# Expert rows u and v of one pick in a single 16 KB gather, each pick weighted and summed as it comes, with query and filter products reshaped beside it

### What is the reference?

```python
def peer(h, wq, subkeys, U, V):            # 8 heads, 16 picks each, 128 x 128 experts
    q = (hf @ wq).reshape(T, PEER_HEADS, PEER_QDIM)
    s1 = einsum('thd,kd->thk', q1, subkeys[0]); s2 = einsum('thd,kd->thk', q2, subkeys[1])
    v1, i1 = top_k(s1, 16); v2, i2 = top_k(s2, 16)
    sc, ci = top_k(all sums v1 + v2, 16)
    e = i1[ci // 16] * 128 + i2[ci % 16]
    g = softmax(sc)
    a = einsum('tkd,td->tk', U[e], h)      # 128 picks for each token
    w = g * gelu(a)
    return einsum('tk,tkd->td', w, V[e])
```

### What was edited?

- The table is one: row e holds the u row and the v row of expert e, 16 KB. One gather brings both for a pick, 60 times 2 MB. Four early slots (one in `x1`, three in `work`) and three later ones (`v`, two in `w_out`); the first two pairs wait only for the picks, the next two for chunk 1, the later slots for chunks 2 and 3, and every reuse for the sum of the pair before.
- The last four picks are gathered apart: four u rows ahead of pair 56, four v rows at the end, of which the last in quarters, as before.
- VectorE goes dot n, sum n-1, dot n+1, ...; picks 1 to 3 stand behind dots 5, 21 and 37, gates are normalised one tile at a time. ScalarE computes each weight apart (gelu, then times the gate) and copies the scores of chunks 1 to 3 ahead of weights 1, 4 and 6; `keep_rows` and the start of the sums come right behind the scores of chunk 0.
- Pick 0 gives the rows of its first 8 picks before it looks for the next 8.
- `rows` uses the split parts in fp32r: `parts` holds high, low and a copy of `hT`, and a product takes two neighbouring ones as its 128 columns, so both halves come at once; two products for each of 16 tiles.
- TensorE gets products of ones that keep it busy: 30 behind the second hidden layer, twice 3 around the turning of the first queries. The bias product comes ahead of the taps. The low part of the filter weights has 128 rows instead of 64.

```diff
@@ opening_tasks, opening_stage
-    tasks = [("hidden", 0)] + stats(0) + [("w3", 0), ("w3", 1), ("hidden", 1), ("hidden_parts", 0)]
+    tasks = [("hidden", 0)] + stats(0) + [("w3", 0), ("w3", 1), ("hidden", 1), ("hidden_parts", 0), ("bias", 0)]
...
+                        pe.wait_ge(constants_landed, 48)
+                        keep_clock(pe, turn_ps, consts["ones"], 30)
...
-                    pe.matmul(out, hidden_parts[0:NFILT, tokens(t)], w3_lo[:, u % 2, :, :].rearrange("p d c -> p (d c)"),
+                    pe.matmul(out, hidden_parts[:, tokens(t)], w3_lo[:, u % 2, :, :].rearrange("p d c -> p (d c)"),
@@ SecondNorm
+        act.activation(self.parts[:, :, 2, :], self.hT[:, :, :], ACT.Copy).then_inc(self.swapped, 1)
...
-                pe.transpose(out[0:OWN, :], self.hT[:, k, :], self.consts["ident"][:, :])
-                mm = pe.matmul(out[OWN:P, :], self.hT[:, k, :], self.consts["ident"][:, :], start=True, stop=True)
+                for y in range(2):
+                    mm = pe.matmul(out, self.parts[:, k, y:y + 2, :].rearrange("p h t -> p (h t)"), self.ident[:, :],
+                                   start=y == 0, stop=y == 1)
@@ Routing.tensor, behind chunk 0 and behind its turned queries
+            if g == 0:
+                keep_clock(pe, acc[:, 1, :], self.consts["ones"], 3)
@@ Routing.pick
+        if g == 0:
+            link(last)
+            dve.wait_ge(self.landed, 32)
+            self.expert_rows(dve, link, g, slice(0, 8))
+            self.next8(dve, link, *pairs)
+            self.expert_rows(dve, link, g, slice(8, 16))
@@ Experts
+    PAIRS = PICKS - 4
+    LATE = PAIRS - 4
...
+    def slot_free(self, pool, n):
+
+        before = [m for m in range(n) if self.slot(m) == self.slot(n)]
+        if before:
+            pool.wait_ge(self.summed, before[-1] + 1)
+        elif self.slot(n) >= len(self.early):
+            pool.wait_ge(self.routing.used, 3 if self.slot(n) == len(self.early) else 4)
+        elif n >= 2:
             pool.wait_ge(self.routing.used, 2)
...
+        pool.indirect_dma_start(self.place(n).rearrange("p x c -> p (x c)"), None, a["peer_uv"],
+                                bass.IndirectOffsetOnAxis(self.routing.picks[:, n:n + 1], 0)
+                                ).then_inc(self.landed[self.slot(n)], 16)
...
+    def weight(self, act, n):
+        act.wait_ge(self.dotted, self.n_dots(n))
+        act.activation(self.weights[:, n:n + 1], self.dots[:, n:n + 1], ACT.Gelu).then_inc(self.gelued, 1)
+        act.wait_ge(self.routing.gated, n // TOPK + 1)
+        act.wait_ge(self.gelued, n + 1)
+        act.activation(self.weights[:, n:n + 1], self.weights[:, n:n + 1], ACT.Identity,
+                       scale=self.routing.gates[:, n:n + 1]).then_inc(self.weighted, 1)
...
+        dve.scalar_tensor_tensor(sums, self.place(n)[:, 1, :], self.weights[:, n:n + 1], sums, ALU.mult, ALU.add
+                                 ).then_inc(self.summed, 1)
@@ scalar block
+            routing.scalar(act, 0)
+            second.keep_rows(act)
             experts.begin_sums(act)
...
+            routing.exponentials(act, 0)
+            tiles = {1: 1, 4: 2, 6: 3}
...
+            for n in range(Experts.PAIRS):
+                if n == Experts.LATE:
+                    experts.last_gelu(act)
+                if n in tiles:
+                    routing.scalar(act, tiles[n])
+                experts.weight(act, n)
@@ vector block
+            for n in range(Experts.LATE):
+                experts.dot(dve, n)
+                if n >= 1:
+                    experts.add(dve, n - 1)
+                g = (n + 11) // TOPK
+                if n >= 5 and n % TOPK == 5 and g < Routing.NH:
+                    routing.pick(dve, link, g)
@@ layouts
+        "peer_uv": np.concatenate([i["peer_u"][0], i["peer_v"][0]], 1), "ln2_g": i["ln2_g"][0], "ln2_b": i["ln2_b"][0],
```

More of the change, by code:

```diff
@@ L1730 @@
-class Experts:
-    LAST = 2 * PICKS
-    ONE_SUM = LAST - 5
-    ON_TENSOR = (LAST - 4, LAST - 2)
-    AFTER_WQ = 5
-    def __init__(self, s, late, small, ring, acc, h1, routing, consts):
-        self.ring, self.acc, self.h1, self.routing, self.consts = ring, acc, h1, routing, consts
-        self.out = late.sb("expert_sums", [P, 2, D])
+        link(dve.tensor_reduce(self.rows[:, :, at], same[:, :, at, :], AX_X, ALU.add))
+        picks = self.picks[:, g * TOPK + at.start:g * TOPK + at.stop]
@@ L1746, in __init__ @@
+class Experts:
+    PAIRS = PICKS - 4
+    ONE_SUM = PAIRS - 1
+    ON_TENSOR = (PICKS - 4, PICKS - 2)
+    FIRST = 4
+    LATE = PAIRS - 4
+    def __init__(self, s, late, sums, small, early, later, last_u, acc, h1, routing, consts):
+        self.early, self.later, self.last_u = early, later, last_u
+        self.acc, self.h1, self.routing, self.consts = acc, h1, routing, consts
         self.X = late.sb("last_rows", [P, D // 2])
@@ L1748, in __init__ @@
         self.bias = late.sb("norm2_bias", [P, D // 2])
+        self.out = sums.sb("expert_sums", [P, 2, D])
         self.dots = small.sb("expert_dots", [P, PICKS])
@@ L1779, in __init__, with slot @@
         self.ready = s.sem("norm2_ready")
-    def place(self, n):
-        return self.ring[n % len(self.ring)]
-    def dve_sums(self, n):
-        return n - sum(n > m for m in self.ON_TENSOR)
-    def gather(self, pool, a, n):
-        if n >= len(self.ring):
-            before = n - len(self.ring)
-            assert before not in self.ON_TENSOR
-            pool.wait_ge(self.used, self.dve_sums(before) + 1)
-        elif n == self.AFTER_WQ:
-            pool.wait_ge(self.routing.used, 2)
-        table, k = (a["peer_u"], n) if n < PICKS else (a["peer_v"], n - PICKS)
-        if n < PICKS and n % TOPK == 0:
-            pool.wait_ge(self.routing.picked, n // TOPK + 1)
-        if n < self.LAST - 1:
-            pool.indirect_dma_start(self.place(n)[:, :], None, table,
-                                    bass.IndirectOffsetOnAxis(self.routing.picks[:, k:k + 1], 0)
-                                    ).then_inc(self.landed[n % len(self.ring)], 16)
-            return
-        pool.wait_ge(self.last_split, 1)
-        quarters = table.rearrange("e (q c) -> (e q) c", q=4)
+    def slot(self, n):
+        n_early, n_late = len(self.early), len(self.later)
+        if n < 2 * n_early:
+            return n % n_early
+        return n_early + (n - 2 * n_early) % (n_early + n_late) if (n - 2 * n_early) % (n_early + n_late) < n_late \
+            else (n - 2 * n_early) % (n_early + n_late) - n_late
@@ new lines, in place, with uses @@
+    def place(self, n):
+        at = self.slot(n)
+        return self.early[at] if at < len(self.early) else self.later[at - len(self.early)]
+    def uses(self, n):
+        return sum(self.slot(m) == self.slot(n) for m in range(n + 1))
+    def slot_free(self, pool, n):
[5 more added lines that the diff above has]
+        elif n >= 2:
+            pool.wait_ge(self.routing.used, 2)
@@ new lines, in last_v, with gather_last_u @@
+    def last_v(self, x):
+        return self.place(self.PAIRS + x // 2)[:, x % 2, :]
+    def gather_last_u(self, pool, a):
+        rows = a["peer_uv"].rearrange("e (x c) -> (e x) c", x=2)
+        pool.wait_ge(self.last_split, 1)
+        pool.wait_ge(self.routing.used, 4)
+        for x in range(4):
+            pool.indirect_dma_start(self.last_u[x], None, rows, bass.IndirectOffsetOnAxis(self.last_picks[:, 0, x:x + 1], 0)
+                                    ).then_inc(self.u_landed[x], 16)
@@ L2151, in _ @@
             routing.split_low(pool, 0)
-            for n in range(Experts.LAST):
-                experts.gather(pool, a, n)
+            for n in range(Experts.PAIRS):
+                if n == Experts.LATE:
+                    experts.gather_last_u(pool, a)
+                experts.gather_pair(pool, a, n)
+            experts.gather_last_v(pool, a)
 def build(nc, a):
```

310 lines of the change are left out of this document (182 added, 128 removed).

### Where does the old version spend its time?

How to read it: one execution, slowest core, us unless ns; L and a number is a source line. 1 busy time by engine, 2 the same in 40 slices (tenths; PEclk the granted TensorE clock), 3 DMA queues, 4 the chain that set the end, 5 groups by cost and what they waited for, 6 DMA issues and landing times.

```text
span 1028.2 us, 9238 instructions; the slowest of 8 cores (1010.0 to 1028.2 us)
## 1 busy us (share of the span) xinstructions
PE 633.3 (62%) x2646; PEld 457.9 (45%) x2646; DVE 685.9 (67%) x946; ACT 246.8 (24%) x384; POOL 406.5 (40%) x241
## 2 busy tenths in 40 slices
PE   2999989999999999999998998500000000000014
PEld 0577779888787777778863643100000000000001
DVE  4777655455545556549765656969898787777774
ACT  1576625424343444320012110210101100000000
POOL 2355540000000000027543015665858669677780
PEclk9988888899999999999999969855555555555556
DMA  8446337635445435549346487999999999999995
GB/s 248 97 142 165 128 115 230 198 124 164 135 152 150 130 109 186 202 162 312 123 156 234 169 310 256 321 343 341 335 345 329 343 339 341 338 331 343 337 344 156
DMA packets 49605, 238.51 MB, mean 232 GB/s; under 512 B 6409, under 2 KB 11849, under 8 KB 29588
## 3 DMA queue, kind: packets, MB, share of 16 engines
q0 software_dynamic: 18608, 134.23, 38.3%
q1 hardware_dynamic: 30948, 103.70, 31.4%
HBM read 227.95 MB, written 9.96 MB: 231 GB/s over the span
## 4 chain that ended last, share of the span: by engine, by line
DMA 20%; PE 13%; DVE 8%; issue 8%; POOL 7%; DVEq 0%; ACT 0%; POOLq 0%; ACTq 0%
DMA expert_rows_x<-peer_v,picks 5%; DMA expert_rows_idft<-peer_v,picks 5%; DMA wq_in_work<-peer_u,picks 5%; POOL expert_rows_w_out L1799 3%; PE mixing_acc L1249 3%; DMA expert_rows_w_out<-peer_v,picks 2%; PE mixing_acc L1260 2%; DMA expert_rows<-peer_u,picks 2%; PE mixing_acc L1413 2%; POOL expert_rows L1799 1%; POOL expert_rows_x L1799 1%; PE mixing_acc L1613 1%; PE mixing_acc L1353 1%; POOL wq_in_work L1799 1%; DVE products L1288 1%
## 5 line engine op out<-in xcount | busy, mean ns | idle before, releaser
L244 PE MATMUL mixing_acc<-ones_sb 128*128 128x128 f32 x48 | 6.9, 304 | 339.1 <-DVE expert_sums L1856 339.1
L244 PEld LDWEIGHTS mixing_acc<-ones_sb 128*128 128x128 f32 x48 | 6.5, 214 | 340.0 <-issue 340.0
L1307 POOL TENSOR_TENSOR products<-products,imaginary_part 128x512 f32<-128x512 f32 x15 | 19.1, 1275 | 332.8 <-DVE products L1288 332.8
L887 PE MATMUL in_acc<-h0T_split,in_w_split 128*128 128x512 f32 (+1 forms) x320 | 123.5, 386 | 4.5 <-DVE in_w_split L146 3.5
L888 PE MATMUL in_acc<-h0T_split,in_w_split 128*128 128x512 f32 (+1 forms) x320 | 123.1, 385 | 0.0
L889 PE MATMUL in_acc<-h0T_split,in_w_split 128*128 128x512 f32 (+1 forms) x320 | 123.0, 384 | 0.0
L146 DVE TENSOR_TENSOR in_w_split<-raw_weights,in_w_split 128x1024 fp32r<-128x1024 f32 x86 | 101.5, 1221 | 30.6 <-ACT in_w_split L140 30.4
L140 ACT ACTIVATE in_w_split<-raw_weights 128x1024 fp32r<-128x1024 f32 x88 | 89.0, 1052 | 23.2 <-DMA raw_weights<-w_in 20.0
L518 PE MATMUL filter_spectrum_acc<-taps_sum_difference,filter_dft 128*128 128x256 f32 x256 | 72.9, 440 | 1.3 <-DVE spectrum_piece L618 0.7
L887 PEld LDWEIGHTS in_acc<-h0T_split,in_w_split 128*128 128x128 f32 x320 | 63.3, 198 | 16.7 <-issue 5.9
L888 PEld LDWEIGHTS in_acc<-h0T_split,in_w_split 128*128 128x128 f32 x320 | 63.4, 198 | 10.4
(11 more groups left out here) (321 smaller groups left out, 1488.9 us busy)
## 6 DMA issues: line engine op xcount, KB each, us to landing
raw_weights<-w_in SPq DMA_DIRECT2D x88, 512.0 KB, 5.3
spectra<-spectrum_piece SPq DMA_DIRECT2D x16, 512.0 KB, 3.4
filter_spectrum<-spectra SPq DMA_DIRECT2D x16, 512.0 KB, 4.5
h<-x SPq DMA_DIRECT2D x4, 1024.0 KB, 12.2
w_out_rows<-w_out SPq DMA_DIRECT2D x4, 1024.0 KB, 7.2
wq_in_Y<-peer_wq SPq DMA_DIRECT2D x4, 1024.0 KB, 7.9
wq_in_w_out<-peer_wq SPq DMA_DIRECT2D x4, 1024.0 KB, 8.9
w_pairs<-f_w SPq DMA_DIRECT2D x8, 256.0 KB, 7.5
```

What stands on the lines that cost most here:

```text
L887: pe.matmul(out, hi, xs[:, 0, k, 0:cols], start=k == 0, stop=False)
```

### What were the times without the change?

| | |
|---|---|
| three runs, median (lowest to highest) | 1045.68 us (1038.42 to 1063.82) |
| profiled execution, time | 1029.78 us |
| its span, slowest core (all cores 1010.0 to 1028.2) | 1028.2 us |
| TensorE, VectorE, ScalarE, GpSimd busy | 62%, 67%, 24%, 40% of the span |
| DMA | 238.5 MB, of which 134.2 MB by GpSimd's queue |

### What was predicted before the run?

The expert stage was taken as a byte stream bound by shared memory at 339 GB/s. Opening 1.5, first gather 2.7, hole 0 (core 1) or 5.5 (core 0), bytes 4: span down 10.6 us, median 1035 us, range 1014 to 1050.

### What happened to the run time?

The edit saved 1.0% of the run time.

The changed kernel takes 1029.4 us (median of four, 1028.0 to 1032.3) where the kernel before took 1043.8 (median of four, 1038.4 to 1063.8). Predicted were 1035 us and no difference of 2%. The medians lie 14.4 us apart. Executions in which the cores of one die ran at a lower clock than the others are left out of the ratio and of the times that follow. The ratio is 0.990 with a 95% interval of 0.985 to 0.995, a gain of about 10 us (5 to 15). The sum of the prediction was 10.6.

A forecast was written before the change was run, and what follows sets the result against it.

The forecast's parts named there:

- The sum of the prediction: Whole kernel: core 1 gains 8.2 us, core 0 13.7; core 1 becomes slowest, so the span falls 10.6 us.
- Bound: Expert stage: a stream of bytes at 339 GB/s, held by memory bandwidth the cores share, not by the engines.
- Rate: Expert stage gathers: half as many, twice as long descriptors save 1%, 4 us; bounds 0 and 61 us.
- First gather: Pick 0: turning the first eight picks into rows before searching the next eight starts gathers 2.7 us earlier, every core.
- The hole: Expert stage start: idle DMA before the query slots open closes, saving 5.5 us on core 0, 0 on core 1.
- my two bounds: Turning of query rows on TensorE: the new `rows` would take 1.9 to 3.7 us; 3.7 taken.
- Rival 1: Expert stage: 16 KB rows go at 352 GB/s instead of 339; span falls 22 us, median 1023; chance 0.22.
- ScalarE's order, slots, tail: Expert stage: slot reuse makes no bubble, delayed scores stay hidden with 9 us to spare, tail unchanged: 0.
- Opening: Filter taps at the start: warming and moving the bias product save 1.5 us; bounds +4.5 to -4 us.
- Taps with 128 rows have the same columns: 0: Opening: low tap products on 128 instead of 64 rows change the time by 0.
- Which core ends last: End of the profiled span: core 1 becomes slowest, falling from 1025.8 to 1017.6 us.
- My scaling of the profile to the median: Whole time: median 1.5% above the profiled run as before, so 1019.2 us profiled gives 1035 us.

The follow-up runs named there:

- run 1: Changed kernel with each pair fetched by two gathers of 8 KB rows from separate u and v tables; 1033.5 to 1038.5 us.
- run 8: Changed kernel with each pair fetched by two gathers of 8 KB rows out of the one table; 1036.0 and 1038.0 us.
- run 4: Kernel before with the opening alone (bias earlier, keep_clock(30), low products with 128 rows); 1042.1 and 1039.2 us.
- run 2: Changed kernel with the old fp32 `rows` back and both keep_clock(3) left out; median 1037.9 us.
- run 3: Changed kernel with the opening undone (bias later, no keep_clock(30), low tap products with 64 rows); 1034.5 and 1033.5 us.
- run 9: Changed kernel without keep_clock(30) and with the low tap products on 64 rows again; 1011.3 to 1013.5 us.
- run 12: Changed kernel without keep_clock(30), repeated on the chip of run 9; 1007.9 to 1009.7 us without the lower clock, ratio 0.984.
- run 6: Changed kernel without keep_clock(30) alone; 1024.9 us (1022.9 to 1026.4).
- run 5: Changed kernel as it is, repeated as a control on another chip beside the kernel before; 1030.7 us, ratio 0.980.
- run 7: Changed kernel with keep_clock(18) in place of keep_clock(30); 1027.4 and 1025.2 us.

### Why the prediction came out as it did

The time lay 6 us from the forecast and the difference stayed under 2%, as forecast. Part of that was luck: two errors in the opening lie against each other, and the scaling to the median stood in for a stretch of lower clock that the sum didn't have. The steps, one by one:

- **Bound.** Right. The rate is set by what two cores share. Core 1 of after starts 6.6 us ahead of core 0 and has 406 GB/s from 592 to 600 us, then 340. Core 1's last packet comes 7 us ahead of core 0's, each by its own count, and in those 7 us core 0 speeds up as well (windows of core 0):

```profile
...
920.00:980.00 60.00, 2.05 (x8) 1.78 (x8) 44.78 (x36) 4.18 (x17) 19.48 (x12) 0.50 0.99 341
980.00:987.00 7.00, 3.06 (x8) 1.10 (x9) 6.78 (x5) 1.98 (x4) 0.00 (x0) 0.50 0.98 394
```

- **Rate.** The mechanism was right and the size was off: 1% and 4 us foreseen, 344 to 345 against 338 to 340 GB/s measured, 1.5 to 2%, with 9968 packets on GpSimd's queue in place of 18608. The stage of a warm core fell by 6.2 us (401.5 to 395.3), and runs 1 and 8 put 7 us on the length of the transfers, each against a run of its own chip. The reading that the shared memory sets the limit was right, and didn't exclude this gain. Rival 1's 352 GB/s wasn't reached.
- **First gather.** 2.7 us foreseen. From VectorE's last common instruction ahead of the picks to the first packet it is 2.4 us less on cores with the late 0.81 (run 4 against after) and 2.8 on cores without; from VectorE's search of the first 8 sums to GpSimd's start it is 7.05 us before and 4.64 after on every core. Right.
- **The hole.** 5.5 us on core 0 foreseen, 0 on core 1. Cold cores of before had 4.5 us more stage than warm ones; after has one length on all. `rows` took 3.79 us, the upper of my two bounds. Run 2 shows the hole when `rows` is long. Right.
- **ScalarE's order, slots, tail.** No bubble, as foreseen; TensorE idled 7 us and not 4. From the last packet to the end it is 12 to 15 us in both kernels.
- **Opening.** 1.5 us foreseen, 2.9 to 3.9 measured by run 3, and the sign came out right by two errors against each other. "Taps with 128 rows have the same columns: 0" is the step that failed: without `keep_clock(30)` it is worth 4.7 us at the first packet (run 9 against run 12). I had compared the cold tap product with the products of L1604 in the earlier trace rows, of one tile height, at 0.39 us; the tap lines themselves have a median of 502 to 508 ns at full clock in the trace of before, and that excess was the price to ask about. At the lower clock it is larger still (0.72 against 0.43 us from start to start). And `keep_clock(30)`, which I credited with the gain, costs 2.3 us at mark A and 3.8 at the first packet (run 6 against run 5): the bias product begins behind it at 25.97 us on core 4 of after, and at 22.25 in run 6, and what it warms is warm after nine taps without it.
- **Which core ends last.** Core 1 foreseen, with 1017.6 us. That took for granted that the 0.81 of the profile before (cores 0 and 1, early) stays. It came late and on six cores, at some 10 us more each. My scaling of the profile to the median (1.5%) covered it without naming it: most executions shown as "before" must have had the late stretch, which is argued from runs 3 to 8, not shown for those four.

The terms as measured: 2.9 to 3.9 the opening, 2.4 to 2.8 the picks, 6.2 the rate and 4.5 the hole on a cold core, so 11.5 to 12.9 for a warm core and 16.0 to 17.4 for a cold one. The ratio of 0.990, about 10 us with an interval of 5 to 15, holds a warm core's sum; the 0.980 of run 5, with an interval of 0.969 to 0.992, holds both. The version that beats both is the changed kernel without `keep_clock(30)`: 1024.9 against 1030.7 us on one chip.

### What carries over to other kernels?

A stream that is at the limit of a shared memory can still gain from longer transfers, here 1.5 to 2% from twice the length. When fewer and larger slots stand in front of a stage, ask what must happen before they run out: here TensorE's short `rows` paid for the 2 MB slots. Price an edit on the instruction's own rows, not on those of a product that looks like it, and count warming products that stand in front of real ones as a delay, since the real ones warm the array as well.

### What was not expected of the hardware?

- A product with 64 rows between products with 128 rows starts 0.44 us behind its neighbour instead of 0.23 at full clock, where the weight load no longer runs beside the product ahead. While the array is cold it is 0.72 instead of 0.43.
- TensorE's granted clock stood at 0.81 for some 160 us, on pairs of cores, from 60 or from some 440 us on; in run 8 cores 2, 3, 6 and 7 had it only from 547 to 551 us on, for some 60 us and then again. Of the three chips of the runs, two had it on most cores, and one in few executions. The Trainium skill (TensorE: Matmul & The Clock Gate, Seeing it yourself, on the peak-current limiter) describes a 13/16 clock that takes a whole die once three cores run dense products. By that rule cores 0 and 1 of after should have had it with cores 2 and 3; the rows show them at 0.99 and 1.00 from 440 to 600 us, so here it came by pairs. What sets it off stays open; no run tried it.
- One core of a pair alone moves 394 to 406 GB/s in such windows, both together 344 each.
- The same kernel had stages of 396.0 us on one chip and 398.2 on another (runs 6 and 12), with 344 to 346 GB/s from 700 to 900 us on the first and 341 or 342 on the second. Why wasn't tried.
